# An MLP's first product turned: weights stationary, tokens moving in 128 columns

## The diff under test

`up_unit` exchanges the two operands of its matmuls: a 128 x 128 piece of the weights is stationary and the 128 columns of a token block move. Four such pieces, one for each quarter of the bank, take the place of one matmul with 512 moving columns, for each of the three terms. The bank then holds hidden columns on the partitions and tokens along the row, so `hidden_turn` with its transposes goes away, and the high and low copies read the squared block in SBUF. The token's scale no longer lies on the partitions there; it comes out of the ReLU, and its square multiplies the MLP's product where that is added to the residual. The diff, without the lines that only declare the new semaphore and the tile `rstd_sq` (128 x 1):

```diff
@@ -954,10 +955,12 @@
                 pe.wait_ge(*lo_ready(n))
                 w_h, w_l = part_hi(n)
                 for kk in range(2):
-                    k, cs = 2 * j + kk, slice(kk * HALF, (kk + 1) * HALF)
-                    nc.tensor.matmul(bank(g)[:], aT_hi[0][:, k, :], w_h[:, cs], start=(k == 0), stop=False)
-                    nc.tensor.matmul(bank(g)[:], aT_hi[0][:, k, :], w_l[:, cs], start=False, stop=False)
-                    mm = nc.tensor.matmul(bank(g)[:], aT_lo[0][:, k, :], w_h[:, cs], start=False, stop=(k == KT - 1))
+                    k = 2 * j + kk
+                    for b in range(4):
+                        cs, dst = slice(kk * HALF + b * P, kk * HALF + (b + 1) * P), bank(g)[:, tile(b)]
+                        nc.tensor.matmul(dst, w_h[:, cs], aT_hi[0][:, k, :], start=(k == b == 0), stop=False)
+                        nc.tensor.matmul(dst, w_h[:, cs], aT_lo[0][:, k, :], start=False, stop=False)
+                        mm = nc.tensor.matmul(dst, w_l[:, cs], aT_hi[0][:, k, :], start=False, stop=(k == KT - 1 and b == 3))
                 mm.then_inc(g_done if j == 3 else unit_used, 1)
 
             def down_unit(f, j):
@@ -994,14 +997,6 @@
                                                   start=(c1 == D and j == i == 0), stop=(j == 3 and i == 2))
                     mm.then_inc(down_done, 1)
 
-            def hidden_turn(f):
-                pe.wait_ge(a_done, f + 1)
-                if f >= 2:
-                    pe.wait_ge(a_lo, f - 1)
-                for j in range(4):
-                    mm = nc.tensor.transpose(psS[f % 2][:, tile(j)], a_sq[f % 2][:, tile(j)], ident[:])
-                mm.then_inc(a_tr, 1)
-
             up_unit(0, 0)
             up_unit(0, 1)
             stream_turn(1, 1)
@@ -1009,10 +1004,6 @@
                 up_unit(f, j)
             for kind, f in mlp_stages()[:-1]:
                 for j in range(4):
-                    if j == 1 and kind == "up" and f == 2:
-                        hidden_turn(0)
-                    if j == 1 and kind == "down" and f + 1 < FF_BLOCKS:
-                        hidden_turn(f + 1)
                     (up_unit if kind == "up" else down_unit)(f, j)
             last_down_units()
 
@@ -1215,12 +1206,9 @@
                     e.then_inc(g_out_act, 1)
                 elif kind == "relu":
                     act.wait_ge(g_done, G_UP + i + 1)
-                    if i == 0:
-                        act.wait_ge(n_rstd, N_MLP + 1)
                     if i >= 2:
-                        act.wait_ge(a_tr, i - 1)
-                    nc.scalar.activation(a_sq[i % 2][:], bank(G_UP + i)[:], ACT.Relu,
-                                         scale=rstd[:, N_MLP:N_MLP + 1]).then_inc(g_out_act, 1)
+                        act.wait_ge(a_lo, i - 1)
+                    nc.scalar.activation(a_sq[i % 2][:], bank(G_UP + i)[:], ACT.Relu).then_inc(g_out_act, 1)
                     act.wait_ge(g_out_act, sum(evacuated_by_act(m) for m in range(G_UP + i + 1)))
                     nc.scalar.activation(a_sq[i % 2][:], a_sq[i % 2][:], ACT.Square).then_inc(a_done, 1)
                 elif kind == "end":
@@ -1241,10 +1229,10 @@
                     cs = slice(FINAL[1], FINAL[2])
                     copy(result[:, cs], result[:, cs], final_act, rstd[:, N_FIN + 2:N_FIN + 3])
                 elif kind == "aT":
-                    act.wait_ge(a_tr, i + 1)
+                    act.wait_ge(a_done, i + 1)
                     if i >= 2:
                         act.wait_ge(*used(UNIT["down", 4 * (i - 2) + 3]))
-                    copy(sqT_hi[i % 2][:], psS[i % 2][:, 0:HALF].rearrange("p (k t) -> p k t", t=P), a_hi)
+                    copy(sqT_hi[i % 2][:], a_sq[i % 2][:].rearrange("p (k t) -> p k t", t=P), a_hi)
 
         @block.gpsimd
         def _(pool):
@@ -1463,6 +1451,8 @@
                                             stream_gain[i][:, ks, None].to_broadcast([P, KT // 2, P]), ALU.mult).then_inc(xg_done, 1)
                 elif kind == "stats":
                     inverse_root(i)
+                    if i == N_MLP:
+                        nc.vector.tensor_scalar(rstd_sq[:], rstd[:, i:i + 1], rstd[:, i:i + 1], None, ALU.mult).then_inc(square_set, 1)
                     if i == N_X:
                         nc.vector.tensor_scalar(q_scale[:], rstd[:, i:i + 1], 1.0 / math.sqrt(D // X_HEADS), None,
                                                 ALU.mult).then_inc(qscale_done, 1)
@@ -1481,7 +1471,7 @@
                     nc.vector.reciprocal(x_inv[:, heads], x_sum[:, heads]).then_inc(sx_inv, 1)
                 elif kind == "aT":
                     dve.wait_ge(a_hi, i + 1)
-                    low(sqT_lo[i % 2][:], quarters(psS[i % 2][:, 0:HALF]), sqT_hi[i % 2][:], a_lo)
+                    low(sqT_lo[i % 2][:], quarters(a_sq[i % 2][:]), sqT_hi[i % 2][:], a_lo)
                 elif kind == "end":
 
                     c = slice(N_FIN + i, N_FIN + i + 1)
@@ -1490,11 +1480,13 @@
                     if i == 2:
                         dve.wait_ge(res_done, 2)
                     dve.wait_ge(turned, 7)
+                    if i == 0:
+                        dve.wait_ge(square_set, 1)
                     if i == 1:
-                        nc.vector.tensor_tensor(X[:, HALF:D], X[:, HALF:D], psO[:, 1, :], ALU.add).then_inc(res_done, 1)
+                        nc.vector.scalar_tensor_tensor(X[:, HALF:D], psO[:, 1, :], rstd_sq[:], X[:, HALF:D], ALU.mult, ALU.add).then_inc(res_done, 1)
                     else:
                         src = psO[:, 0, :] if i == 0 else bank(G_END)[:, 0:ENDS[3] - ENDS[2]]
-                        nc.vector.tensor_tensor(X[:, cs], X[:, cs], src, ALU.add).then_inc(res_done, 1)
+                        nc.vector.scalar_tensor_tensor(X[:, cs], src, rstd_sq[:], X[:, cs], ALU.mult, ALU.add).then_inc(res_done, 1)
                     dve.wait_ge(res_done, i + 1)
                     if i == 0:
                         dve.wait_ge(final_gain_loaded, 16)
```

More of the change, by code:

```diff
@@ L290, in hybrid_layer @@
     q_scale = small("q_scale", 1)
+    rstd_sq = small("rstd_sq", 1)
     first_var, second_var = small("first_var", 1), small("second_var", 1)
@@ L414, in hybrid_layer @@
         n_log, n_rough, n_var, eps_set = sem("n_log"), sem("n_rough"), sem("n_var"), sem("eps_set")
-        chain = sem("chain")
+        chain, square_set = sem("chain"), sem("square_set")
         gate_zeroed, gate_hi, gate_lo, gate_low = sem("gate_zeroed"), sem("gate_hi"), sem("gate_lo"), sem("gate_low")
@@ L430, in hybrid_layer @@
         pTx_tr, pTx_out = sem("pTx_tr"), sem("pTx_out")
-        a_done, a_tr, a_hi, a_lo = sem("a_done"), sem("a_tr"), sem("a_hi"), sem("a_lo")
+        a_done, a_hi, a_lo = sem("a_done"), sem("a_hi"), sem("a_lo")
         down_done, part_var, final_act, final_dve = sem("down_done"), sem("part_var"), sem("final_act"), sem("final_dve")
```

## What the kernel has to compute

```python
def _rmsnorm(x, g):
    x32 = x.astype(jnp.float32)
    y = x32 * lax.rsqrt(jnp.mean(x32 * x32, axis=-1, keepdims=True) + EPS) * g.astype(jnp.float32)
    return y.astype(x.dtype)
...
def _sq_relu_mlp(h, w_up, w_down):
    a = jax.nn.relu(h @ w_up)
    return (a * a) @ w_down
...
    m = _rmsnorm(mem, g_mem)
    for _ in range(DEPTH):
        x = x + _hybrid_mixer(_rmsnorm(x, g_mix), w_in, b_forget, w_out)
        x = x + _cross_attention(_rmsnorm(x, g_xattn), m, w_xq, w_xk, w_xv, w_xo)
        x = x + _sq_relu_mlp(_rmsnorm(x, g_mlp), w_up, w_down)
    return _rmsnorm(x, g_final)
```

## The kernel as it stood

| what | before |
|---|---|
| time, median of 3 runs (lowest to highest) | 414.87 us (414.58 to 435.46) |
| the profiled execution's own time | 415.51 us |
| its span on the slowest core (all cores) | 413.6 us (410.9 to 413.6) |
| TensorE matmul busy | 402.3 us (97%), 2110 instructions |
| TensorE weight load busy | 346.1 us (84%), 2110 instructions |
| VectorE busy | 292.1 us (71%) |
| ScalarE busy | 288.7 us (70%) |
| HBM read | 80.19 MB, 196 GB/s over the span |
| chain that ended last | TensorE 75%, DMA 8%, VectorE 6%, ScalarE 4% |

### One profiled run, no edit

The page is one execution under the profiler, slowest core; times in us unless marked ns, Lnnn a source line. Parts: engine busy times, 40 slices in busy tenths (PEclk is TensorE's granted clock), DMA queues, the critical chain, the costliest instruction groups (busy, mean ns, idle before and its releaser), DMA issues.

```text
span 413.6 us, 5757 instructions; the slowest of 8 cores (410.9 to 413.6 us)
## 1 busy us (share of the span) xinstructions
PE 402.3 (97%) x2110; PEld 346.1 (84%) x2110; DVE 292.1 (71%) x442; ACT 288.7 (70%) x435; POOL 23.5 (6%) x19
## 2 busy tenths in 40 slices
PE   8999999999999999999999999999998999999994
PEld 8887878888788888999999998788876878888883
DVE  2545622347758667889998859894478899988784
ACT  3645767456658766979986655785484999888752
POOL 1000000005310201210200000000000000000000
PEclk9999999999999999999999999999999999999999
DMA  6999636923265101043119999999999799999801
GB/s 142 250 182 256 223 127 201 278 60 100 59 155 148 51 4 54 20 138 105 53 60 263 286 221 314 286 302 305 337 338 305 252 293 323 324 321 314 321 27 51
DMA packets 57939, 81.16 MB, mean 196 GB/s; under 512 B 6264, under 2 KB 31176, under 8 KB 57768
## 3 DMA queue, kind: packets, MB, share of 16 engines
q1 hardware_dynamic: 57784, 80.73, 66.0%
q0 software_dynamic: 128, 0.07, 0.1%
HBM read 80.19 MB, written 0.89 MB: 196 GB/s over the span
## 4 chain that ended last, share of the span: by engine, by line
PE 75%; DMA 8%; DVE 6%; SPq 4%; ACT 4%; issue 2%; ACTq 0%; DVEq 0%
PE psG L720 18%; PE psO L974 9%; PE psG L617 4%; PE psG L618 4%; PE psG L619 4%; DMA xT<-in_xT 4%; DVE w_lo L1285 3%; PE psO L754 3%; PE psS L743 3%; PE psG L958 3%; PE psG L960 3%; PE psG L959 3%; DMA x_nat<-in_x 2%; PE psG L785 2%; PE psG L786 2%
## 5 line engine op out<-in xcount | busy, mean ns | idle before, releaser
L1285 DVE TENSOR_TENSOR w_lo<-raw,w_hi 128x1024 fp32r<-128x1024 f32 (+1 forms) x119 | 139.4, 1210 | 41.0 <-ACT w_hi L1022 40.6
L1022 ACT ACTIVATE w_hi<-raw 128x1024 fp32r<-128x1024 f32 (+1 forms) x127 | 128.7, 1047 | 33.4 <-DMA raw<-in_w_in 19.6
L720 PE MATMUL psG<-hT_hi,w_hi 128*128 128x512 f32 (+1 forms) x128 | 46.9, 366 | 0.4 <-ACT q_rows L1022 0.4
L720 PE MATMUL psG<-hT_hi,w_lo 128*128 128x512 f32 (+1 forms) x128 | 45.7, 357 | 0.0
L720 PE MATMUL psG<-hT_lo,w_hi 128*128 128x512 f32 (+1 forms) x128 | 45.6, 356 | 0.0
L1261 POOL TENSOR_TENSOR w_lo<-raw,w_hi 128x1024 fp32r<-128x1024 f32 x8 | 20.1, 2516 | 167.1 <-ACT w_hi L1022 167.0
L1127 ACT ACTIVATE k_hh<-k_scaled 64x512 fp32r<-64x512 f32 (+1 forms) x32 | 18.0, 564 | 15.8 <-DVE k_scaled L1396 15.4
L720 PEld LDWEIGHTS psG<-hT_hi,w_hi 128*128 128x128 f32 x128 | 24.1, 188 | 3.0 <-ACT q_rows L1022 0.8
L720 PEld LDWEIGHTS psG<-hT_hi,w_lo 128*128 128x128 f32 x128 | 24.0, 188 | 2.6
L720 PEld LDWEIGHTS psG<-hT_lo,w_hi 128*128 128x128 f32 x128 | 24.1, 188 | 2.2
L958 PE MATMUL psG<-w_hi,aT_hi 128*128 128x512 f32 x64 | 25.1, 392 | 0.0
(11 more groups left out here) (240 smaller groups left out, 915.7 us busy)
## 6 DMA issues: line engine op xcount, KB each, us to landing
raw<-in_w_up SPq DMA_DIRECT2D x32, 512.0 KB, 12.4
raw<-in_w_down SPq DMA_DIRECT2D x32, 512.0 KB, 13.6
raw<-in_w_in SPq DMA_DIRECT2D x23, 512.0 KB, 7.0
xT<-in_xT SPq DMA_DIRECT2D x16, 256.0 KB, 8.6
x_nat<-in_x SPq DMA_DIRECT2D x8, 512.0 KB, 6.5
raw<-in_w_out SPq DMA_DIRECT2D x8, 512.0 KB, 12.5
raw<-in_w_xv SPq DMA_DIRECT2D x8, 512.0 KB, 15.4
raw<-in_w_xq SPq DMA_DIRECT2D x8, 512.0 KB, 18.1
```

Source lines behind the costliest of these rows:

```text
L720: mm = nc.tensor.matmul(dst, w[:, tile(k)], h[:, k, tok], start=(r == 0), stop=(r == 3 * KT - 1))
L1022: nc.scalar.activation(dst, src, ACT.Copy, scale=scale).then_inc(done, 1)
L1285: nc.vector.tensor_tensor(dst, src, hi.bitcast(f32), ALU.subtract).then_inc(done, 1)
```

## Timing with the edit

Run time went up by 8.9%.

The changed kernel takes 452.31 us (451.79 to 452.5, 4 runs), the kernel before 414.98 us (414.58 to 435.46, 4 runs). The ratio is 1.0894, with a 95% interval of 1.0878 to 1.0911: 37.3 us slower. Runs in which some cores had a lower granted clock than the others are left out of every ratio and of the times of the experiments; the 435.46 us of the kernel before is one of them.

The account below looks back on a forecast made before the run. TensorE was taken as the limit: 768 matmuls at 0.11 us (84.5 us) replace 43.5 us, less 3.5 us of transposes, 37.5 us more, or 41 at 0.115 us; 414.9 + 39 gives 454 us, range 444 to 540 us.

Parts of the forecast that it names:

- TensorE is the limit where the change acts: From 318.37 to 401.98 us TensorE is busy 82.99 of 83.61 us, so every nanosecond added there moves the end.
- a floor of 0.11 us set by the weight load: In the turned first product, each of 768 matmuls costs 0.11 us, 84.5 us in all against 43.5 us before.
- the middle of the sums for 0.11 and 0.115 us each: Net loss of the MLP stage: 37.5 us at 0.11 us a matmul, 41 us at 0.115 us; 39 us was taken.
- the removed transposes give 3.5 us: Removing the 32 transposes, 0.44 us for four, takes 3.5 us off TensorE.
- the freed waits of ScalarE and VectorE lie off the chain: These freed waits, like the square of the scale, lie off the TensorE chain; no time was counted for them.
- worse case: 128-column matmuls of the product go at full fp32 pace, 768 x 0.216 = 166 us, bringing 534 us.
- a load hidden fully: Weight loads hide, 0.067 us a matmul, 51 us in all, about 419 us; chances: faster 0.03, within 2% 0.10.

## Review

### Why the prediction came out close

The kernel became 37.3 us slower, from 414.98 to 452.31 us, and the cause is the weight load. The change makes 768 matmuls with 128 moving columns out of 192 with 512, and each of the 768 loads a 128 x 128 piece of weights of its own; a matmul cannot follow the one ahead faster than its load, 0.111 us, where a quarter of the old matmul would have been 0.057 us. Loading only 64 columns a piece, with the number of matmuls and the moving columns kept, brought the distance to 0.060 us and the time to 414.69 us; moving only 64 columns, with the loads kept, left it at 0.11 us while the clock was full.

- That TensorE is the limit where the change acts, so that each nanosecond added there moves the end: held. The MLP stage grew by 37.3 us (92.9 to 130.2 us), the same as the time.
- That the cost of a matmul stops falling with its moving columns, at a floor of 0.11 us set by the weight load: held. It was read from matmuls with 256 columns (0.12 us), from 64-column passes and from transposes (0.11 us each). The Trainium skill states in "TensorE: Matmul & The Clock Gate", section "LDWEIGHTS (loading the stationary operand)", that a load takes its columns divided by 1.2 in ns, whatever the rows: an estimate of 107 ns for 128 columns and 53 ns for 64. In the traces the distance of two matmuls is 111 ns with 128 loaded columns; the 60 ns with 64 do not contradict it, though 128 moving columns may bind there.
- The transposes were weak support for that floor, and that they showed the same 0.11 us may be chance. Their load records are short: 139 ns, near the 134 ns of the product's loads with 64 columns, where the distance was 0.060 us, and far from the 192 ns with 128. Full fp32 passes of 256 columns at 0.216 us would make 0.108 us for 128 (an estimate), so their moving columns may set their pace; no run tells. The 64-column passes, with load records of 188 ns, carry the reading.
- The size was off by 2 us, in the price of the matmul: the prediction took 39 us as the middle of the sums for 0.11 and 0.115 us each. Measured were 0.111 us, 768 x 0.111 = 85.2 us, 41.7 us more than 43.5; the lower of its two sums, 37.5 us, was the one that came.
- That the removed transposes give 3.5 us: as a term beside the slower product this fits (41.7 - 3.5 = 38.2 us, less the 0.8 us of idle time that vanished, 37.4 us; measured 37.3). Alone they are not worth all of it to the kernel. With the product put back and the transposes left out it was 2.0 us faster, as on the slowest core TensorE then waited 2.7 us in place of 0.6 us for VectorE's low copies.
- That the freed waits of ScalarE and VectorE lie off the chain: nearly. TensorE had idled 0.78 us of this stage, 0.6 us of it for the first squared block, and idled no more; the slower product lets VectorE catch up. The prediction put this at nothing.
- Its worse case, full fp32 pace with 128 columns at 0.216 us and 534 us in all, did not come, nor did a load hidden fully at 0.067 us and 419 us. Its 0.067 us for the moving columns alone were no bad guess (0.060 us was reached once the load was halved); what failed in it is that the load hides.

### What to carry to other kernels

Before turning a product, count its weight loads: in fp32r here a matmul cost the larger of its load (0.111 us for 128 columns) and its moving columns (0.227 us for 512, 0.12 us for 256), so 128 moving columns left about half of TensorE's pace unused (with 64 loaded columns such a matmul took 0.060 us). Transposes that cost 0.11 us each and only 32 times are cheap beside that. Look for the floor in the trace of the kernel at hand: its matmuls with the fewest moving columns (here 64, at 0.11 us) stand there already. Check that their load records are as long as those of the product to be turned.

### What the runs showed of the hardware that was not expected

With 64 moving columns a matmul, each with its 128 x 128 load, the granted clock fell from full (2.4 GHz) to half (1.2 GHz) at 317.3 us, and stood at 0.50 until 378 us; the run took 523.42 us. From 313.9 us to the fall TensorE ran such matmuls at 0.11 us each. The records show TensorE busy in 3.70 of 3.70 us around the fall and in 52.40 of the 52.40 us behind it, so their busy share did not foretell it. The changed kernel itself, with 128 moving columns at the same distance, kept 1.00 through its 130.2 us. In the run with 64 columns the clock came back in full, but only for a time: during a `down` block of 512-column matmuls (372.9 to 381.2 us) it rose, it was 1.00 from 379 to 385 us, and in the next `up` block it fell to 0.50 again. The 0.91 and 0.94 below are means of stretches that hold both levels:

```profile
376.00:378.00 2.00, 2.00 (x6) 1.57 (x5) 1.59 (x2) 1.49 (x2) 0.00 (x0) 0.50 0.15 27
378.00:382.00 4.00, 4.00 (x22) 3.35 (x21) 2.90 (x4) 2.69 (x3) 0.00 (x0) 0.91 0.65 185
382.00:386.00 4.00, 4.00 (x36) 4.00 (x36) 2.48 (x3) 1.55 (x2) 0.00 (x0) 0.94 1.00 342
386.00:390.00 4.00, 4.00 (x20) 4.00 (x20) 1.57 (x2) 1.06 (x1) 0.00 (x0) 0.50 0.72 236
```

The load slowed with the clock: its record went from 192 to 333 ns and the distance from 0.11 to 0.21 us, though its 128 columns were the same. The Trainium skill, "TensorE: Matmul & The Clock Gate", section "What's actually happening", says that the clock is set by how busy the engine has been recently; taken as the busy share of the records, that would give the same clock in this run as in the changed kernel, which is not what was measured, and the measurement decides. Why the clock took the two differently stays open.
